# Projection, MLP, input embedding and final norm of a decoder trunk in one block

**Trace summary.** One profiled execution on the slowest core, in us unless ns is written; L12 is line 12 of the kernel. 1 busy time (PEld: TensorE's weight loads), 2 busy tenths in 40 slices (PEclk: granted clock), 3 DMA queues, 4 the chain that ended last, 5 costly groups with the idle time before them and its releaser, 6 DMA issues. The chain is left out here.

```text
span 2985.5 us, 63108 instructions
## 1 busy us (share of the span) xinstructions
PE 2725.1 (91%) x27386; PEld 2249.3 (75%) x27386; DVE 1177.9 (39%) x2663; ACT 1005.3 (34%) x2027; POOL 413.1 (14%) x366
## 2 busy tenths in 40 slices
PE   6999968999999999999878999896999999999595
PEld 3777755566666666666657888796999999999584
DVE  2121132577777777777762110215222122221513
ACT  2121122555555555555532010205223322133312
POOL 0000000211111111211101010111221212221010
PEclk9999968999999999999978999998999999999898
DMA  3203062001001010100001100201111111111011
GB/s 150 87 20 125 10 225 80 25 2 36 21 18 36 3 36 9 30 27 11 14 6 71 46 33 37 87 28 43 45 47 49 42 49 42 49 42 42 32 44 67
DMA packets 59074, 139.42 MB, mean 47 GB/s; under 512 B 5184, under 2 KB 37184, under 8 KB 53600
## 3 DMA queue, kind: packets, MB, share of 16 engines
q1 hardware_dynamic: 55680, 126.65, 12.3%
q10 hardware_dynamic: 3168, 9.44, 1.1%
HBM read 119.54 MB, written 16.54 MB: 46 GB/s over the span
## 5 line engine op out<-in xcount | busy, mean ns | idle before, releaser
L1664 PE MATMUL psum<-hT,rkv_w 128*64 128x256 f32 (+1 forms) x3072 | 412.6, 395 | 10.1 <-DMA rkv_w<-in_w_pair 8.7
L1664 PEld LDWEIGHTS psum<-hT,rkv_w 128*64 128x64 f32 x3072 | 212.9, 138 | 114.6 <-issue 30.3
L163 PE MATMUL psum<-ff_high,ff_w_high 128*128 128x352 f32 x768 | 247.7, 323 | 0.0
L163 PE MATMUL psum<-ff_low,ff_w_high 128*128 128x352 f32 x768 | 246.3, 321 | 0.0
L163 PE MATMUL psum<-ff_high,ff_w_low 128*128 128x352 f32 x768 | 246.1, 320 | 0.0
L1986 POOL TENSOR_TENSOR ff_w_low<-ff_raw,ff_w_high 128x1024 fp32r<-128x1024 f32 x64 | 153.5, 2399 | 615.4 <-ACT ff_w_high L1981 615.4
L2407 DVE TENSOR_TENSOR rwkv_out<-rwkv_out,psum 128x352 f32<-128x352 f32 x192 | 100.0, 521 | 254.7 <-PE psum L163 254.7
L163 PE MATMUL psum<-h_high,ff_w_high 128*128 128x352 f32 x576 | 185.8, 323 | 0.4 <-POOL ff_w_low L1986 0.4
L163 PE MATMUL psum<-h_low,ff_w_high 128*128 128x352 f32 x576 | 184.7, 321 | 0.0
L163 PE MATMUL psum<-h_high,ff_w_low 128*128 128x352 f32 x576 | 184.6, 321 | 0.0
L2403 DVE TENSOR_TENSOR ff_low<-ff_up,ff_high 128x352 fp32r<-128x352 f32 x96 | 57.6, 600 | 314.5 <-ACT ff_high L2387 314.5
(11 more groups left out here) (352 smaller groups left out, 5779.4 us busy)
## 6 DMA issues: line engine op xcount, KB each, us to landing
ff_raw<-in_w_ff SPq DMA_DIRECT2D x64, 512.0 KB, 3.7
rkv_w<-in_w_pair SPq DMA_DIRECT2D x24, 512.0 KB, 4.1
merge_w<-in_w_mix SPq DMA_DIRECT2D x8, 1152.0 KB, 6.4
rwkv_out<-in_kc ACTq DMA_DIRECT2D x4, 2048.0 KB, 13.7
ple_w<-in_w_ple SPq DMA_DIRECT2D x8, 640.0 KB, 4.0
w_qk<-in_w_qk SPq DMA_DIRECT2D x3, 1536.0 KB, 7.2
w_kv<-in_w_kv SPq DMA_DIRECT2D x3, 1536.0 KB, 10.0
rwkv_out<-in_xT SPq DMA_DIRECT2D x2, 2112.0 KB, 10.9
```

The lines of the kernel that those rows point to most:

```text
L163: last = nc.tensor.matmul(acc[:, n, 0:TT], a[:, k, :], b[:, k, at], start=k == 0 and b is x_hi and a is w_hi, stop=k == kt - 1 and a is w_lo)
L1664: mm = nc.tensor.matmul(ahead[half[a], 0:width(v)], w3[:, k, n * P + a * C:n * P + a * C + C], hT[:, k, cols(v)], start=k == 0, stop=k == ...
```

**Starting point.**

| | us |
|---|---|
| median of 3 runs (2983.30 to 2985.57) | 2983.51 |
| the profiled execution: its time / its span | 2987.55 / 2985.50 |
| TensorE busy in the span | 2725.1 (91%) |
| VectorE, ScalarE, GpSimd busy | 1177.9, 1005.3, 413.1 |

**Task.**

```python
x = x + mixed @ w_out
h = rmsnorm(x, norm_mlp)
x = x + jnp.square(jax.nn.relu(h @ w_ff1)) @ w_ff2      # w_ff1: 1024 x 4096
h = rmsnorm(x, norm_ple)
x = x + jax.nn.sigmoid(h @ w_ple_gate) * (p @ w_ple)    # p: 256 features per token
y = rmsnorm(x, norm_final)
# rmsnorm(x, g): x * rsqrt(mean(x * x) + 1e-6) * g
```

**Change tried.**

`residual_projection`, `mlp`, the load of p, `gated_stage` and the final `rms_norm` become one function, `trunk_end`, with one block. What it does differently:

- The root of a norm is one factor per token, so it can be applied after a product. ScalarE now writes the high part as x times the norm's weight, without the root (a copy with a scale), and VectorE the low part in one instruction. The MLP's relu becomes a VectorE instruction on the accumulator, max(acc, 0) * root, and ScalarE keeps square and high part. In the embedding VectorE multiplies the gate's accumulator by the root, and ScalarE takes the sigmoid of that.
- Squares, sums and high parts of a norm follow each tile of x as it is finished: those of the MLP's norm beside the projection, those of the embedding's norm beside the down products of the last eighth. The first up tile takes all products with the high part, then two of the three ones-matmuls, then the products with the low part.
- The embedding runs over thirds of tokens: for each third all eight tiles, 24 turns in all, each with 24 gate matmuls and 2 branch matmuls. Its weights are loaded and split anew for each third (512 KB and a separate 128 KB). The final norm of a third (sums, ones-matmul, Ln, Exp, eight outputs, store) lies among the turns of the next third; that of the last third follows at the end.
- The first and the last eighth are written out where they differ; buffers that are no longer in use are laid over (`mixed` by the high parts, the merge's high part by most low parts and p, its low part by the hidden layer and later by gate, product and output). `w_out`, `w_ff` and `w_ple` chunks go through the same two slots with running counters.

The core of the diff (SyncE's embedding loads, TensorE, ScalarE, VectorE, in this order):

```diff
+                for i in range(NT * KT):
+                    t = i % KT
+                    load(i, ins["w_ple"][t, :, 0:KT * P], PLE0 + i - 1)
+                    pe_p.wait(sp, "branch", i - 2)
+                    sp.dma_start(branch_w[:, i % 2, :], ins["w_ple"][t, :, KT * P:]).then_inc(branch_in[i % 2], 16)
...
+                def third(c, n, q):
+                    w = [tile_w(m, c % 2) for m in (w_hi, w_lo)]
+                    for k in range(KT):
+                        for i, (a, b) in enumerate(terms(w, h, k)):
+                            last = nc.tensor.matmul(acc[c % 2][:, n, 0:TT], a, b[:, at[n]], start=k == 0 and i == 0, stop=k == KT - 1 and i == 2)
+                    pe_s.done(f"up{c}_{n}", last)
...
+                def first_up():
...
+                    for k in range(KT):
+                        pe.wait_ge(h_done, k + 1)
+                        for i, m in enumerate(w):
+                            for n in cut:
+                                nc.tensor.matmul(acc[0][:, n, 0:TT], m[:, k, :], h_high[k][:, at[n]], start=k == 0 and i == 0, stop=False)
+                    pe.wait_ge(added, KT - 1)
+                    for n in range(2):
+                        summing(n, 6 + n, summed)
+                    for k in range(KT):
+                        pe.wait_ge(low_done, k + 1)
+                        for n in cut:
+                            last = nc.tensor.matmul(acc[0][:, n, 0:TT], w[0][:, k, :], h_low[k][:, at[n]], start=False, stop=k == KT - 1)
+                            if k == KT - 1:
+                                pe_s.done(f"up0_{n}", last)
+                    pe.wait_ge(root, 1)
+                    summing(2, 6, summed)
...
+                            if c >= 2:
+                                vec_s.wait(pe, f"relu{c - 2}_{n}", q)
+                            elif first:
+                                pe.wait_ge(proj_add, TILES)
+                            else:
                                 vec_s.wait(pe, f"add{KT - 2 + c}_{n}", q - 1)
...
+                for i in range(NT * KT):
+                    n, t = divmod(i, KT)
+                    pe.wait_ge(split_lo, PLE0 + i + 1)
+                    vec_p.wait(pe, "scale", i - 2)
...
+                        for m, (a, b) in enumerate(terms(w, h, k)):
+                            last = nc.tensor.matmul(psum[:, 6 + i % 2, 0:TT], a, b[:, at[n]], start=k == 0 and m == 0, stop=k == KT - 1 and m == 2)
+                    pe_p.done("gate", last)
...
+                    vec_p.wait(pe, "mul", i - 2)
+                    for k in range(2):
+                        last = nc.tensor.matmul(psum[:, i % 2, 0:TT], branch_w[:, i % 2, k * P:(k + 1) * P], pT[:, k, at[n]], start=k == 0, stop=k == 1)
+                    pe_p.done("branch", last)
+                    if i == 0:
+                        pe.wait_ge(g_added, KT - 1)
+                        for m in cut:
+                            summing(m, 3 + m, g_summed)
+                    if t == 1 and n:
+                        pe.wait_ge(last_added, (KT - 1) * n)
+                        if n > 1:
+                            pe.wait_ge(last_root, 2 * n - 2)
+                        summing(n - 1, 3, last_summed)
...
+                def high_part(n, k, arrived):
+                    arrived()
+                    nc.scalar.activation(h_high[k], x[:, k, :], ACT.Copy, scale=gain(f"norm_{n}", k)).then_inc(norms[n][0], 1)
...
+                for t in range(TILES):
+                    if t + 2 < TILES:
+                        proj_weights(t + 2)
+                    elif t == TILES - 2:
+                        ff_weights(0, 0, True)
...
+                    high_part("mlp", t, arrived)
+                    square("mlp", t)
+                ff_weights(1, 0, True)
...
+                for i in range(NT * KT):
+                    n, t = divmod(i, KT)
+                    if i + 2 < NT * KT:
+                        ple_weights(i + 2)
+                    if t == 2 and n:
+                        last_root_of(n - 1)
+                    vec_p.wait(act, "scale", i)
+                    act_p.done("sigmoid", nc.scalar.activation(gate[:, i % 2, :], gate[:, i % 2, :], ACT.Sigmoid))
+                    vec_p.wait(act, "add", i)
...
+                    act_p.done("square", nc.scalar.activation(sq[:, t % 2, 0:TT] if t else total[:, at[n]], x[:, t, at[n]], ACT.Square))
...
+                for t in range(TILES):
+                    vec.wait_ge(proj_full, t + 1)
+                    nc.vector.tensor_tensor(thirds(x[:, t, :]), thirds(x[:, t, :]), acc[t % 2][:, :, 0:TT], ALU.add).then_inc(proj_add, 1)
+                    if t >= 2:
+                        total_of("mlp", t - 1)
+                    if 1 <= t <= 3:
+                        low_of("mlp", t - 1)
+                low_of("mlp", 3)
+                low_of("mlp", 4)
+                total_of("mlp", 7)
+                for k in range(5, KT):
...
                         for n in cut:
+                            pe_s.wait(vec, f"up{c}_{n}", q)
+                            vec_s.done(f"relu{c}_{n}", nc.vector.scalar_tensor_tensor(up[:, c % 2, at[n]], acc[c % 2][:, n, 0:TT], 0.0, rinv[:, at[n]], ALU.max, ALU.mult))
...
+                for i in range(NT * KT):
+                    n, t = divmod(i, KT)
+                    pe_p.wait(vec, "gate", i)
+                    vec_p.done("scale", nc.vector.tensor_tensor(gate[:, i % 2, :], psum[:, 6 + i % 2, 0:TT], rinv[:, at[n]], ALU.mult))
+                    if i:
+                        last_total(i - 1)
+                    act_p.wait(vec, "sigmoid", i)
+                    pe_p.wait(vec, "branch", i)
+                    vec_p.done("mul", nc.vector.tensor_tensor(prod[:, i % 2, :], gate[:, i % 2, :], psum[:, i % 2, 0:TT], ALU.mult))
+                    vec_p.wait(vec, "mul", i)
+                    vec_p.done("add", nc.vector.tensor_tensor(x[:, t, at[n]], x[:, t, at[n]], prod[:, i % 2, :], ALU.add))
+                    if n and 3 <= t <= 6:
+                        for k in (2 * (t - 3), 2 * (t - 3) + 1):
+                            output(n - 1, k)
+                last_total(NT * KT - 1)
+                for k in range(KT):
+                    output(NT - 1, k)
```

More of the change, by code:

```diff
@@ L2253, in _, with low_part @@
+                for k in range(0, KT, 2):
+                    sp.wait_ge(last_y, 2 * KT + k + 2)
+                    sp.dma_start(y_out[:, k:k + 2, at[2]], y[0][:, k:k + 2, :]).then_inc(y_stored[0], 16)
+                sp.wait_ge(y_stored[0], 16 + 16 * KT // 2)
+                sp.wait_ge(y_stored[1], 16)
             @block.gpsimd
             def _(pool):
-                for t in range(KT):
-                    act_s.wait(pool, "high", t)
-                    pool_s.done("low", split_low(nc, raw, parts, t % 2))
+                def low_part(s, count):
+                    pool.wait_ge(split_hi, count)
+                    nc.gpsimd.tensor_tensor(w_lo[:, s, :], raw[:, s, :], w_hi[:, s, :].bitcast(F32), ALU.subtract).then_inc(split_lo, 1)
@@ L2259, in _, with summing @@
+                for t in range(TILES):
+                    low_part(t % 2, t + 1)
+                with pool.Fori(0, FFQ) as q:
+                    for c in range(EIGHTH):
+                        low_part(c % 2, EIGHTH * q + (FF0 + c + 1))
+                for i in range(NT * KT):
+                    low_part(i % 2, PLE0 + i + 1)
             @block.tensor
             def _(pe):
-                for t in range(KT):
-                    pool_s.wait(pe, "low", t)
-                    vec_s.wait(pe, "add", t - 2)
+                def summing(n, bank, summed):
+                    nc.tensor.matmul(psum[:, bank, 0:TT], ones, total[:, at[n]], start=True, stop=True).then_inc(summed, 1)
@@ L2378, in eighth, with up_tiles @@
+                ff_weights(1, 0, True)
+                for n in range(2):
+                    root_of("mlp", n, 6 + n)
+                root_of("mlp", 2, 6)
+                inverse_root("mlp")
+                act_s.begin(act)
+                def up_tiles(q, first):
+                    if not first:
+                        ff_weights(0, q, False)
                     for c in ups:
-                        weights(c + 1)
+                        if not (first and c == 0):
+                            ff_weights(c + 1, q, first)
@@ new lines, in _, with last_total, output @@
+                vec.wait_ge(norms["ple"][5], NT + 1)
+                def last_total(i):
+                    n, t = divmod(i, KT)
+                    if not t:
+                        return
+                    act_p.wait(vec, "square", i)
+                    if t > 1:
+                        vec.wait_ge(last_added, (KT - 1) * n + t - 1)
+                    nc.vector.tensor_tensor(total[:, at[n]], total[:, at[n]], sq[:, t % 2, 0:TT], ALU.add).then_inc(last_added, 1)
+                def output(n, k):
+                    vec.wait_ge(last_root, 2 * n + 2)
+                    if n == 2 and k == 0:
```

(2 more changed lines are left out.)

496 lines of the change are left out of this document (226 added, 270 removed).

**Effect.** Faster: a run takes 2.8% less time than it did.

| | before | changed |
|---|---|---|
| median of 4 runs each, us | 2983.7 (2983.3 to 2985.57) | 2900.68 (2896.44 to 2901.26) |
| ratio, 95% interval | | 0.9718 [0.9704, 0.9731] |
| the profiled execution: its time / its span | 2987.55 / 2985.50 | 2901.26 / 2899.44 |

The forecast was 2897, range 2882 to 2928. I compare the two traces from the start of one matmul to the start of another: the last projection matmul, the first of MLP tile 1, the last of the MLP, the last branch matmul, the end of the span.

What follows compares the result with a forecast made beforehand. TensorE bounds the MLP; three joins leave it mostly idle, each beginning with a wait for the sum of squares. Savings 30.3 + 1 + 32.8 + 22.3 = 86.4 us take 2983.5 to 2897, range 2882 to 2928.

Steps and rivals of the forecast that it cites:

- First join: From the last projection product to MLP tile 1: 45.4 us becomes 14.2, 31.2 us less, with squares and sums under the projection.
- Weights of MLP tile 2: Early in the MLP: these weights come late, their split queued behind the root; 0.9 us given back.
- MLP: Relu moved to VectorE at 0.52 us costs nothing; seven first tiles going to thirds gain 1.2 us, say 1.
- D: Rival, chance 0.05: VectorE becomes the MLP's bound, deciding from 3.83 us per third; 103 us more, 3000.
- Second join: After the MLP: gate third 2 starts at 16 us; with the embedding, 163.68 us becomes 130.9, 32.8 less.
- Embedding: The other 22 thirds take 5.01 us each, bound by TensorE, with weight loads having 1.8 us to spare.
- charges of 1, 1.5 and 1: In the embedding: 1 us for each of two final-norm roots in ScalarE's queue, 1.5 for the store ahead of one load.
- End: After the last branch product: 9.6 us to the last output, then 3.9; 13.5 against 35.8, 22.3 us less.
- B: Rival, chance 0.13: the embedding becomes bound by its weights, deciding from landings of 5.8 us; with 8, 2921.
- the sign that I had named for B: In the embedding: waits of TensorE for GpSimd's low part would show that weights bound it.
- C: Rival, chance 0.03: a switch of tables holds ScalarE for twice its record of 1.28 us, at roots and joins; 2909.
- E: Rival, chance 0.03: a wait keeps the first products behind the norm, so the joins stay and 2983 remains.

**Why the forecast held, step by step.**

- *First join*: right, 31.55 for 31.2. Its chain was right in detail: wait for the last sum 0.81 (forecast 0.8), clock 1.00, no wait for a low part. The runs that undo parts show that the place of squares and root makes 20 us.
- *Weights of MLP tile 2*: wait 1.09 net for 0.9, gone when the split is put ahead of the root.
- *MLP*: relu 0.524 for 0.52; without the late weights the MLP takes 721.46, 1.4 less than before, for a forecast of 1.2. D falls: VectorE has room for two more of the instruction in each third.
- *Second join*: gate third 2 came at 16.34 for 16. What made the join long before was only in part the sum of squares to which I put down the whole wait of 17.9 us: the last addition to x ended at 2786.60, but the first square began at 2792.34, behind the block of its own in which the kernel before loads p. In the first join the same step took 0.4 us. No run put that block back alone.

```profile
2786.08 0.52 DVE L2407 TENSOR_TENSOR rwkv_out<-rwkv_out,psum 128x352 f32<-128x352 f32 x1 [1.39 <-PE psum L163]
2786.87 0.34 SPq L140 DMA_DIRECT2D pT<-in_pT  x1
2792.34 1.08 ACT L202 ACTIVATE ple_total<-rwkv_out 128x1056 f32<-128x1056 f32 x1 [28.10 <-PEq L136]
```

- *Embedding*: the term that was mis-sized, 29.5 for 32.8 with the second join. Undisturbed turns cost what was forecast, 5.00 us from one turn's last branch matmul to the next for 5.01. Three turns were longer: 5.79 behind the first root, 6.86 behind the store, 8.95 behind the second root. That is 0.8, 1.9 and 3.9 us for charges of 1, 1.5 and 1, so what failed is the second root. At either root ScalarE's wait for multiply and add was 1.15, as counted (1.1); but in most turns, the one ahead of each root among them, GpSimd overlaps the addition and the wait is 2.5, and the second root also began late because of the store. Some 1.5 us of the 3.9 were matmuls at half the clock, which I had not charged.
- *End*: 23.2 for 22.3. From the end of the last branch product to the last output are 9.7 us for 9.6; behind it 2.9 for 3.9.
- *Rivals*: the sign that I had named for B did show, TensorE waiting for GpSimd's low part (5.6 us), but B falls all the same: landings took 3.6 and, doubled, 4.7 us, and with the same loads in another order of the queues the waits went but for 0.6 us. C falls by the 0.01 us after a table load; E by the products that follow the projection at once.
- *The total*: 2900.7 for 2897. The misses of the parts, +0.3, -3.3 and +0.9 us, cancel in part; that the total is nearer than its worst term is luck.

**What to carry to other kernels.**

A factor per token can wait until after the product; that pays where its chain lies bare, here 20 of the 31.5 us of the first join for squares and root. Once the joins are closed the order in the helpers' queues is what is left: a root ahead of a weight split, a store ahead of a load, a subtraction on GpSimd beside a sum on VectorE; moving them gave 11 us more by segments. To finish work early by thirds cost 7.5 us in the loop for an end 10.1 shorter; with the queues in order the loop's side was 1.45. Both sides have to be counted.

**What the runs showed that I had not expected.**

- The addition of two SBUF tiles of 352 columns takes 0.53 us alone and 1.83 where it meets a GpSimd subtraction: the collision that I had counted for whole tiles only.
- The wait of 2.56 us in turn 21 was followed by matmuls at half the clock in the changed kernel (granted clock 0.72 over the next 6 us); the same wait, 2.56, in the run with the squares late was not (1.00), and there the turn took 7.42 in place of 8.95. So that fall cost 1.5 us, and the same instructions can meet it or not: of seven profiles with this wait at 2.5 to 2.6 us, five show it.
- The place of the last projection matmul varied by 4.7 us between profiles of kernels that are the same up to there (2013.48 to 2018.14): more than some of the effects studied, which is why segments were compared.
